# One decoder layer on eight cores: the softmax stage, the output projection and the FFN without common ends between them, and one weight fetch moved later

### What is the reference?

```
proj = rms_norm(h, norm1_w) @ w_in                    # 3592 columns
o_a  = gated delta rule on group A (4 heads)           # stage 1
o_b  = softmax(q1 k1) v - lam * softmax(q2 k2) v       # stages 2 and 3 (4 heads, causal)
mix  = concat(rms_norm(o_a) * silu(dz), rms_norm(o_b) * 0.8)
h    = h + mix @ w_out                                 # stage 4, 1024 x 1024
u    = causal_dwconv3(rms_norm(h, norm2_w) @ w_up) + b # stage 5, 1024 x 5632
h    = h + (silu(gate) * up) @ w_down                  # stage 5, 2816 x 1024
```

### Which lines change?

The common ends between stages 3 and 4 and between stages 4 and 5 go on all five engines, and each place gets the waits that its own data and buffers need.

- TensorE: the first two banks of stage 4 wait for `dve_raw` of the last group, the next four for its "mr", and each block for the mix parts that it reads. The first pairs of the FFN wait for the residual adds of blocks 15, 16 and 14, whose banks they take, and each tile of pass 0 for the transposes of its own blocks.
- SyncE: waits for the last value product of stage 3, then loads `xr`; the broadcast of the norm weight `w2r` is issued third. The waits for all transposes go.
- GpSimd: `wup0b` is issued after the residual add of block 9 (`NOB - 8`), `Wd` after the last `hn` and all transposes, `wup1` directly behind `Wd`.
- Memory: `Wd`, the buffers `uacc`, `sg` and `act` move, so that those of stage 5 lie over nothing that stage 4 uses at the same time; `Wd` now lies over `w2r`, `xr`, `hsq` and `hn`.

```diff
@@ pe_wo
             if n >= 6:
                 P.wait_ge(o_dve.sem, o_dve.at["res", (n - 6) // 2, n % 2])
+            elif n < 2:
+                P.wait_ge(at_dve.sem, at_dve.at["raw", LAST_G])
+            else:
+                P.wait_ge(at_act.sem, at_act.at["mr", LAST_G])
+            if half == 0:
+                P.wait_ge(at_dve.sem, at_dve.at["mix", mix_ready(ob)])
@@ pe_ff_up
+        if pas == 0 and i == 0:
+            b = hn_blocks(tt)
+            if tt == 0:
+                P.wait_ge(o_act.sem, o_act.at["hnT", 0])
+            for r in range(2):
+                P.wait_ge(hT_in[r], 16 * len([ob for ob in range(1, b + 1) if ob % 2 == r]))
+        if n < 3:
+            for w in range(2):
+                last = max(u for u in range(2 * NOB) if u % 6 == 2 * n + w)
+                P.wait_ge(o_dve.sem, o_dve.at["res", last // 2, last % 2])
@@ pool_program
-        phase_end(G, 3)
+        G.wait_ge(o_dve.sem, o_dve.at["res", NOB - 8, 1])
         pool_wup(wup0b, 9, 2, 0, wup0b_in)
+        for ob in range(NOB - 3, NOB):
+            G.wait_ge(o_dve.sem, o_dve.at["hn", ob])
+        for r in range(2):
+            G.wait_ge(hT_in[r], 16 * 8)
         pool_wd(0)
-        phase_end(G, 4)
         pool_wup(wup1, 0, 11, 1, wup_in[1])
@@ sp_program
-        phase_end(SP, 3)
-        SP.dma_start(out=w2r[:], in_=nw_d[1:2, :].partition_broadcast(128)).then_inc(w2_in, 16)
+        SP.wait_ge(at_pe.sem, at_pe.at[LAST_V])
         for ob in OBS:
+            if ob == 2:
+                SP.dma_start(out=w2r[:], in_=nw_d[1:2, :].partition_broadcast(128)).then_inc(w2_in, 16)
...
-        for r in range(2):
-            SP.wait_ge(hT_in[r], 16 * 8)
-        phase_end(SP, 4)
+        ND = len(ff_downs)
```

More of the change, by code:

```diff
@@ L300, in build_program @@
     wup0b = sb(fh, "wup0b", [128, 2 * 2048], BF16)
-    Wd = sb(fh, "Wd", [128, 11 * 1024], BF16)
+    hss = bufs(fh, "hss", 3, [128, 4], F32)
     ph = contextlib.ExitStack()
@@ L307, in build_program @@
     hn = bufs(ph, "hn", 2, [128, D], BF16)
-    hss = bufs(ph, "hss", 3, [128, 4], F32)
     wo_ps = banks(ph, "wops", 6)
@@ L311, in build_program @@
     ph.close()
+    Wd = sb(fh, "Wd", [128, 11 * 1024], BF16)
+    uacc = [bufs(fh, "uacc%d" % a, 2, [128, 384], F32) for a in range(3)]
+    sgt = bufs(fh, "sg", 2, [128, 384], F32)
+    actT = [bufs(fh, "act%d" % a, 11, [128, 384], BF16) for a in range(2)]
     rs_.close()
@@ L314, in build_program @@
     wup1 = sb(ph, "wup1", [128, 11 * 2048], BF16)
-    uacc = [bufs(ph, "uacc%d" % a, 2, [128, 384], F32) for a in range(3)]
-    sgt = bufs(ph, "sg", 2, [128, 384], F32)
-    actT = [bufs(ph, "act%d" % a, 11, [128, 384], BF16) for a in range(2)]
     up_ps = banks(ph, "upps", 6)
@@ L722, in phase_end, with mix_ready, hn_blocks @@
         E.wait_ge(phase, 5 * n)
+    LAST_V = ("O", NP - 1)
+    LAST_G = NG - 1
+    def mix_ready(ob):
+        return 0 if ob == 0 else max(g for g in range(1, NG) if groups[g][1] // 512 == (ob - 1) // 4)
+    def hn_blocks(tt):
+        return (FT[tt][0] + FT[tt][1]) // 128
+    LAST_ON = {r: max(ob for ob in range(NOB) if ob % 3 == r) for r in range(3)}
     def hs(h):
@@ L1108, in pe_program @@
         at_walk(pe_halo_score, pe_score, pe_halo_value, pe_value, pe_den, pe_ms)
-        phase_end(P, 3)
         P.wait_ge(wo_in, 16 * 8)
@@ L1114, in pe_program @@
                 pe_hT()
-        phase_end(P, 4)
         ff_walk(pe_ff_up, pe_ff_down)
-        phase_end(P, 5)
+        phase_end(P, 3)
     def act_sq(b):
@@ L1436, in act_program @@
         at_walk(act_halo, act_exp, lambda: None, lambda p: None, act_den, act_ms)
-        phase_end(A, 3)
         for ob in range(NOB + 1):
@@ L1442, in act_program @@
                 act_hnT()
-        phase_end(A, 4)
         act_ff_up(*ff_pairs[0])
@@ L1448, in act_program @@
         act_ff_gate(*ff_pairs[-1])
-        phase_end(A, 5)
+        phase_end(A, 3)
     def dve_xn(b):
@@ L1775, in dve_program @@
         dve_at_walk(dve_halo_mask, dve_acc, dve_raw, dve_o, dve_close)
-        phase_end(V, 3)
         V.wait_ge(w2_in, 16)
@@ L1782, in dve_program @@
         dve_hn(NOB - 1)
-        phase_end(V, 4)
         for n in range(len(ff_pairs) + 1):
@@ L1792, in dve_program @@
         dve_ff_down(1, NFT - 1)
-        phase_end(V, 5)
+        phase_end(V, 3)
     def pool_hi(tt, cc):
@@ L1914, in pool_program @@
         pool_wd(1)
-        phase_end(G, 5)
+        phase_end(G, 3)
     def sp_ff_load(n):
@@ L1987, in sp_program @@
             sp_hT(ob)
-        for r in range(2):
-            SP.wait_ge(hT_in[r], 16 * 8)
-        phase_end(SP, 4)
+        ND = len(ff_downs)
         for r in range(3):
             SP.wait_ge(hr_out[r], 16 * len([ob for ob in range(1, NOB) if ob % 3 == r]))
-        ND = len(ff_downs)
         for n in range(3):
@@ L2001, in sp_program @@
             SP.wait_ge(h_out[r], 16 * len([n for n in range(ND) if n % 3 == r]))
-        phase_end(SP, 5)
+        phase_end(SP, 3)
     pe_program()
```

### Where does the old version spend its time?

How to read it: one execution, slowest core, us unless ns; L and a number is a source line. 1 busy time by engine, 2 the same in 40 slices (tenths; PEclk the granted TensorE clock), 3 DMA queues, 4 the chain that set the end, 5 groups by cost and what they waited for, 6 DMA issues and landing times.

```text
span 2151.8 us, 41416 instructions; the slowest of 8 cores (2136.2 to 2151.8 us)
## 1 busy us (share of the span) xinstructions
PE 1784.2 (83%) x10611; PEld 987.9 (46%) x10611; DVE 1567.2 (73%) x2843; ACT 1450.7 (67%) x2521; POOL 331.6 (15%) x484
## 2 busy tenths in 40 slices
PE   3788778888888887667688989898966899999998
PEld 2556657465656566223232222222222455555554
DVE  3788887969696776465677877888834767878766
ACT  4877778777878685456569999999923534444444
POOL 3431231324232342000002000000020100010000
PEclk9788998999999898788889999999988899999999
DMA  8501011010100022211107000000089822142131
GB/s 180 88 12 60 21 41 50 11 51 10 41 11 2 21 43 38 59 49 35 35 3 127 1 1 1 1 1 1 1 181 266 164 90 88 60 112 81 69 99 60
DMA packets 60323, 121.87 MB, mean 57 GB/s; under 512 B 22850, under 2 KB 32066, under 8 KB 58052
## 3 DMA queue, kind: packets, MB, share of 16 engines
q1 hardware_dynamic: 39652, 92.46, 14.0%
q0 software_dynamic: 20448, 26.76, 8.4%
HBM read 108.21 MB, written 33.55 MB: 66 GB/s over the span
## 4 chain that ended last, share of the span: by engine, by line
PE 53%; DVE 14%; ACT 13%; issue 12%; DMA 4%; POOL 1%; SPq 1%; DVEq 1%; ACTq 0%; POOLq 0%
PE upps L1087 12%; PE downps L1099 7%; PE pO L1033 7%; PE slot L1012 5%; ACT PT L1368 4%; PE projps L769 4%; DVE acc L1491 3%; PE coreps L874 3%; PE coreps L868 3%; PE dfps L971 3%; DMA xr<-xl 3%; PE dfv L986 2%; DVE PaP L1673 2%; PE coreps L871 2%; DVE raw L1685 1%
## 5 line engine op out<-in xcount | busy, mean ns | idle before, releaser
L1368 ACT ACTIVATE PT<-slot 128x1024 bf16<-128x1024 f32 x368 | 343.5, 1047 | 7.3 <-PE slot L1012 6.7
L1417 ACT ACTIVATE uacc<-upps,pp_s 128x384 f32<-128x384 f32 (+1 forms) x264 | 165.4, 635 | 251.6 <-PE upps L1087 242.7
L1733 DVE SCALAR_TENSOR_TENSOR uacc<-upps,pp_s,uacc 128x384 f32<-128x384 f32 (+1 forms) x528 | 270.7, 568 | 32.0 <-ACT uacc L1417 31.6
L1033 PE MATMUL pO<-PT,Vd 128*128 128x512 bf16 (+3 forms) x832 | 243.2, 374 | 20.1 <-DVE raw L1685 17.7
L1491 DVE SCALAR_TENSOR_TENSOR acc<-stg,pp_s,acc 128x512 f32<-128x512 f32 (+1 forms) x252 | 220.7, 884 | 8.6
L769 PE MATMUL projps<-xnT,wbuf 128*128 128x512 bf16 (+2 forms) x832 | 211.2, 403 | 8.2 <-ACT rsb L1205 3.8
L1673 DVE TENSOR_TENSOR PaP<-PaP,PT 128x1024 bf16<-128x1024 bf16 x240 | 175.5, 731 | 22.0 <-ACT PT L1368 2.4
L1012 PE MATMUL slot<-qTd,kTd 64*128 64x512 bf16 (+3 forms) x832 | 159.0, 374 | 26.7 <-ACT PT L1368 24.5
L1099 PE MATMUL downps<-Wd,act 128*128 128x512 bf16 x704 | 155.4, 382 | 3.4 <-DVE act L1743 3.4
L1087 PE MATMUL upps<-hnT,wup 128*128 128x386 bf16 (+1 forms) x1056 | 155.7, 309 | 2.0 <-DVE uacc L1733 2.0
L1087 PE MATMUL upps<-hnT,wbuf 128*128 128x386 bf16 (+1 forms) x864 | 130.9, 313 | 21.2 <-SPq L721 19.7
(11 more groups left out here) (228 smaller groups left out, 3480.6 us busy)
## 6 DMA issues: line engine op xcount, KB each, us to landing
out<-ht SPq DMA_DIRECT2D x48, 512.0 KB, 4.4
ht<-out SPq DMA_DIRECT2D x32, 512.0 KB, 4.0
xt<-xl SPq DMA_DIRECT2D x22, 512.0 KB, 4.0
xs<-xnT SPq DMA_DIRECT2D x8, 1024.0 KB, 4.0
xr<-xl SPq DMA_DIRECT2D x16, 512.0 KB, 6.0
wbuf<-w_in POOLq DMA_DIRECT2D x56, 128.0 KB, 3.9
Wd<-w_down POOLq DMA_DIRECT2D x22, 256.0 KB, 14.7
wup<-w_up POOLq DMA_DIRECT2D x16, 352.0 KB, 22.7
```

The costliest lines, as they stand in the source:

```text
L1033: ins = P.matmul(pO[:, m * 512 + off:(m + 1) * 512], lhsT=Vd[:, kb * 512 + hp * 128:kb * 512 + (hp + 1) * 128], rhs=PT[p % NPT][:, m * 512 ...
L1368: A.activation(out=PT[p % NPT][:], in_=slot(("S", p))[:], func=AF.Exp, scale=0.125).then_inc(at_act.sem, 1)
L1417: A.activation(out=uacc[n % 3][w][:, 0:N], in_=up_ps[(2 * n + w) % 6][:, 2:N + 2], func=AF.Identity, scale=pp[:, wc + 2:wc + 3], bias=pp[: ...
L1733: V.scalar_tensor_tensor(out=uacc[n % 3][w][:, 0:N], in0=up_ps[(2 * n + w) % 6][:, j:j + N], scalar=pp[:, wc + j:wc + j + 1], in1=uacc[n % ...
```

### What were the times without the change?

| | us |
|---|---|
| median of 3 runs | 2166.68 (2165.48 to 2242.93) |
| the profiled execution | 2154.57 |
| its span (core 3, the slowest) | 2151.8 |
| spans of the 8 cores | 2136.2 to 2151.8 |
| TensorE busy in the span | 1784.2 (83%) |
| VectorE | 1567.2 (73%) |
| ScalarE | 1450.7 (67%) |
| GpSimd | 331.6 (15%) |

### What did the forecast say?

The projection was taken as bound by a chain of residual loads, not TensorE, then a 20 us hand-over. An earlier start, no stall, costlier `wup0b` and shorter hand-over gave 22 us: 2132.6 profiled, plus 12.1, 2144.7 us; range 2126 to 2161.

### What happened to the run time?

The kernel now needs 1.4% less time.

The changed kernel took 2131.08 us in the median of 4 runs, the kernel before 2166.08 us in 4 runs beside it; the ratio of the undisturbed runs is 0.9857 (95% interval 0.9827 to 0.9886). The forecast was 2144.7 us with a range of 2126 to 2161. Single runs in which the cores of one die ran slower are left out of all ratios and, but for the first two medians above, out of all medians and means. From the first session to the second the changed kernel's median moved by 3.2 us (2130.94 and 2127.76), that of the kernel before by 11.9 us (2165.48 and 2153.57).

A forecast was written before the change was run, and what follows sets the result against it.

The forecast's parts named there:

- the stall that stays: Rival, projection block 4: SyncE's own traffic or `wup0b` causes the stall, 13.6 us come back, 2158.3 us; chance 0.17.
- Step 1: Start of the projection: first matmul at 1567.2 instead of 1569.7, the add of block 3 2.5 us earlier.
- Step 2: Projection without `Wd` traffic: block 4's load lands in 5.9 us instead of 18.8; 16.1 us gained by block 6.
- Step 3: `wup0b` fetched mid-projection, after the add of block 9: costs 5.5 us, with bounds of nothing and 9.2 us.
- the ratio of the stall: In the projection's stall, 15 us lost for 25.8 us of software traffic, 0.6; gives 5.5 us for `wup0b`.
- The upper figure: Price of `wup0b` mid-projection if every software packet delays the other queue in full: 9.2 us, one such DMA's landing.
- R: Start of the add of block 16, late in the projection: 1655.4 against 1666.0, 10.6 us earlier.
- Step 4: Hand-over from projection to FFN: first `Wd` product at R + 38, 1693.4 before 1716.96, 23.5 us earlier.
- Step 5: Late `Wd` fetch, from 1665.1: there at 1688, wanted at 1693.4, with 5 us to spare.
- Wd decides: Rival, first `Wd` product: `wup1` shares the queue evenly, both end at 1733; slower by 16, 2183 us; chance 0.05.
- The sum: Whole kernel: 22 us gained, profiled execution 2154.57 to 2132.6, span 2151.8 to 2129.8.
- The carry-over: Whole kernel: the runs' median, 2166.68, lies 12.1 us above the profiled execution; carried over, this gives 2144.7 us.

The follow-up runs named there:

- e4: Changed kernel with SyncE issuing the residual load of block k + 3 ahead of the transpose of block k; 2112.65 us, ratio 0.9804.
- e3: Kernel before with its common ends, but `wup0b` fetched after the add of block 9 and `Wd` after stage 4's common end; 2140.01 us, ratio 0.9929.
- e5: Changed kernel with only the common end between stages 3 and 4 put back; 2129.11 us, ratio 0.9890.
- e2: Changed kernel, common ends still gone, but `wup0b` and `Wd` fetched at the old place and buffers laid out anew; 2135.76 us, ratio 0.9907.
- e9: Changed kernel with `wup0b` fetched right after the last group's square instead of after the add of block 9; 2126.90 us, ratio 0.9858.
- e8: e4 with `wup0b` fetched right after the last group's square instead of after the add of block 9; 2106.69 us, ratio 0.9786.
- e6: Changed kernel with only the common end between stages 4 and 5 put back; 2139.37 us, ratio 0.9937.
- e7: Changed kernel with GpSimd's last two fetches swapped, `wup1` ahead of `Wd`; 2158.85 us, ratio 1.0029.

### Why was the prediction right, point by point?

*The bound.* Right that the projection was not TensorE's and that the chain ran through loads, one for two blocks (e4). The DMA share of 1.13 was read beside it as engines that are full; e4 shows that reading to be wrong. It did no harm to the sum, since the cadence was kept for its terms, but it stood as the argument for the rival of the stall that stays. The Trainium skill, "Perfetto Trace Analysis", section "Identifying the Most-Contended Engine", says that occupancy misleads for DMA because there are 16 engines, and that HBM utilization is to be used instead. The rows of e4, 262 and 335 GB/s at one share, agree that the share misleads; their GB/s are all bytes that the DMA engines moved.

*Step 1.* The start came as said, 1567.67 (forecast 1567.2), and block 3 at 1584.90 (1584.3). How much of its 2.5 us reaches the end was sized too high: 0.6 to 2.1 (e3, e5). The loads of the later blocks hang on SyncE's chain, so an earlier start need not pass through them whole; where it is lost is not shown.

*Step 2.* Block 4 at 1589.69 (1589.7), block 6 at 1599.01 (1599.8). That the software fetches caused the stall is shown from both sides: e2 brings it back, e3 takes it away alone, and e9 shows that `wup0b` by itself does not make it.

*Step 3.* The cost of `wup0b`, 5.5 us by the ratio of the stall, measured 6.4 (e9). The ratio of 0.6 mixed two prices that the runs keep apart. An estimate from the earlier trace rows: of the 25.8 us of software traffic 6.9 are `wup0b`'s and 18.9 `Wd`'s, by their 1.05 and 2.88 MB. `Wd` cost 15.8 us where it stood (e2 to e9), `wup0b` 6.4 in the middle (e9) and nothing to be seen at the start (e8): each close to its own time when it meets the chain. That the mixed ratio came out near is luck. The cadence outside it: 1589.69 to 1619.36 for six blocks, 4.9 us each (5.01). The upper figure, 9.2 us, is not reached in the changed kernel; in e4, where the chain waits less, the price is 9.0 us (e8 against e4). The Trainium skill, "DMA: Bandwidth & Descriptors", section "Queues, rings and completion order", has the rule of turns from which the prediction worked out the 9.2; e8 against e4 agrees with that figure in size, e9 does not. What e4's trace shows is that two transposes land after about 10 us instead of 5.6; in the changed kernel two loads take 7.65 and 7.47 us on the chain instead of 6. The step's figure was right for its kernel and would have been too low for a faster one.

*R*, the add of block 16, came at 1653.39, forecast 1655.4. In the mean of the cores it came 11.1 us earlier (105.9 to 94.8), forecast 10.6.

*Step 4.* R + 38.8 us to the first product with `Wd` (forecast R + 38), first gated product R + 8.8 (R + 9.2). The common end was worth 12.4 us by itself (e6), forecast 12.9 (50.9 to 38).

*Step 5.* `Wd` was issued at 1663.3 (forecast 1665.1); the last of its DMAs was issued at 1668.5 and none took over 20.2 us, so it was there by 1688.7, at least 3.3 us before its use (5 forecast). e7 shows what the margin is worth: the rival "Wd decides" had its place and its price right. With `Wd` landing 58 us after GpSimd was released, the kernel was 0.3% slower than before, where the rival had put no gain at 52 us and a loss of 16 at 68. That the queue would share evenly between the two fetches, the rival's condition, was not so.

*After the first `Wd` product.* The forecast went down from 23.5 us there to 22 for the end, 1.5 us lost in the first tile because TensorE can lead by three pairs only. The table has 23.0 and 21.8, a loss of 1.2, but in another place: in the mean of the 8 cores 0.3 us are lost in the first tile, 0.5 between the last two tiles' products (25.71 us apart on nearly every core, 25.23 before), and the rest in the last product, whose length scatters by over 1 us from core to core. The last stretch is 431.6 to 432.5 us in all kernels without the common end before the FFN (e7, which also waits for `Wd`, has 433.5), against 431.0, 430.8 and 431.3 with it. Between the last two products e5 and e6, with one common end each, both have 25.36 on most cores. What sets this stays open.

*The sum.* The gain at R was 0.5 us larger than forecast, that of the hand-over 1.0 smaller (11.9 for 12.9), the loss behind it 0.3 smaller. That 22 stands against 21.8, and 2129.8 against 2129.7 for the span, is therefore luck in part: each term is good to about 1 us, and the errors cancel.

*The carry-over.* The sum was made against the profiled execution and held to 0.1 us there. It was then carried to the median of three runs, 12.1 us above the profiled one. That difference was not a property of the kernel: in the later sessions the kernel before had medians of 2153.57, 2153.29 and 2155.69. The median forecast, 2144.7, missed by 13.6 us, 12.1 of them for this reason, inside its range.

### What carries over to other kernels?

A common end between stages turns the last items' latency on every engine into idle time of the bounding one. Its price is read by setting the same stretch side by side with and without it: from the last add to the first product with `Wd` it is 50 us against 38. Not every common end is worth that: the one between stages 3 and 4 cost 0.6 to 2.1 us. A bulk fetch set beside a chain of small transfers is paid for by the chain, so put it where the DMA engines are idle (`wup0b`: nothing to be seen there, 6 to 9 us more in the middle) or where its consumer is far away, and keep fetches of one queue in the order of their use. In a queue that runs in order, what is waited for by the next round goes ahead of what waits for this one: that exchange alone gave 13 us, more than half of what the whole change did by the table.

### What did the runs show of the hardware that was not expected?

- The DMA share of a stretch stayed at 1.11 to 1.12 while the traffic rose from 262 to 335 GB/s (changed kernel and e4).
- With GpSimd's `Wd` fetch in flight, one transpose issue held SyncE's queue for 14.05 us (before, 11.5 to 14.1 over the cores) and 15.38 us (e2, 13.6 to 15.6). With `wup0b` alone in flight it depends on the kernel: the longest is 1.9 to 3.6 us by core in the changed kernel, and two of 4.4 to 6.3 us stand on every core of e4.
- GpSimd's queue served its fetches in order of issue: behind `wup1` a DMA of `Wd` took 35.5 to 44.6 us to land (e7), ahead of it 8.8 to 20.2 us.
- Issuing `wup0b` took GpSimd 8.51 us before and under the first adds (e8) and 8.54 us beside those of blocks 10 and 11 (changed kernel); what changes with the traffic is the landing, 3.2 and 8.9 us in the median.
